# The delta rule's own part of a tile spread over two periods, with four PSUM banks for the recurrence and two for score tiles

## The chip, the cores and the metric

The kernel runs on all 8 cores of one Trainium2 chip. The batch has 16 sequences and each core computes two of them, one after the other, with no traffic between cores. The metric is the device time in microseconds (us) of the slowest core, the median of several executions. Engine names are those of the profile: PE is TensorE's matmul part and PEld its weight loads, DVE is VectorE, ACT is ScalarE, POOL is GpSimd, SP is SyncE. Each engine works through its own instruction stream strictly in the order in which the program emits it, and waits on semaphores for the others.

## The reference, cut to what matters

One decoder block over 2048 tokens of width 1024. Its middle part is two mixers side by side: sparse attention ("NSA", 8 heads of 64, in compressed, selected and window branches) and a gated delta rule ("GDN", 4 heads of 128, chunks of 64 tokens). The results are normalised, multiplied by an output matrix, and a SwiGLU layer follows. The delta rule is where the change lies:

```python
a = where(strict, (kb @ k.T) * decay, 0)          # per chunk and head
tmat = inverse(a + eye)
u = tmat @ (v * beta);  w = tmat @ (kb * exp(gc))
qk = where(incl, (q @ k.T) * decay, 0)
def step(S, ...):                                  # chunk after chunk
    v_new = u_i - w_i @ S
    o = (q_i * exp(gc_i)) @ S + qk_i @ v_new
    S = S * exp(g_last) + (k_i * exp(g_last - gc_i)).T @ v_new
```

The attention part is, for each head, branch and block of 512 queries: scores of a 128-key tile, exp, and the product with the values, summed over key tiles; then division by the row sum and a gate.

## The kernel before, in words

Each sequence passes five stages with a barrier of all engines between them: `proj`, `gproj`, `mix`, `out`, `ffn`. The change touches `mix` alone, where the two mixers are interleaved instruction by instruction.

**Attention.** `nsa_schedule` (L93) writes one fixed list of steps, `SCHED`. A step `st` is a score tile n: PE writes up to 512 columns of scores (and a mask) into bank `STB[n % NST]`, ACT takes the exp into `PT[n % 5]`. Three tiles later (`LAG`) a step `pv` multiplies `PT` with the values into one of two banks `OUTB`. A step `out` has DVE drain that bank through short dependent operations on `sm` into `tmpo`, which POOL adds to `onsa`. Steps `top` and `sel` choose the selected blocks; `sq`, `rms` and `tp` normalise and transpose a finished block of 512 tokens (ACT squares, POOL takes the root, DVE writes `onbf`, PE transposes, DVE writes `QK`). There are 576 score tiles a sequence. PE may start score tile n only when the exp of tile n - NST is done (L973).

**Delta rule.** It goes over 16 tiles of 128 tokens (two chunks each). `pre` is the tile's own part, which doesn't need the state: D (decays; ACT takes abs and exp into `Eb`, POOL multiplies into `EA` and `EQ`), K (DVE multiplies it by `EA` into X0), KQ and T (DVE writes `qkT`, `kbg`, `kdd`), XT (transpose), then the inverse by repeated squaring: at level l PE computes X, Y and M products, ACT copies X, DVE copies Y and adds M, and level l+1 needs all three. W ends it (ACT writes `wTn`). `scan` is the part that carries the state: for each chunk V (ACT copies `vnew`), O (DVE writes `osb`), D0/D1 (DVE adds POOL's `Stmp` to it twice, once into the bf16 state `Sbf` that the next V multiplies by, once into the f32 state `Sst`); at the end OQ, a norm by POOL (`osq`, `gs`, `onb`), OT (transpose) and DVE's product with `zT`.

**Order.** `mixers` (L942) walks every engine through 17 periods of 11 slots. In period p a slot emits one step of `pre(p)`, then some attention tiles, then one step of `scan(p-1)`, then some more tiles. `PRE_STEPS` and `SCAN_STEPS` (L900) say which uses of a bank fall into which slot: each squaring level has one slot and the next level the next slot; W is in slot 10 and the V that needs it in slot 0 of the next period. `SHARE` spreads the attention tiles evenly (by columns) over the half slots, up to 9 slots before the end: 33 to 40 tiles a period, 8 in the last one, none after its slot 1.

**Banks.** PSUM has 8 banks: three `STB` for score tiles, two `OUTB`, three `RECB` for all uses of the recurrence. The latter are handed out in turn in the order of emission (`REC_ORDER`), and `rec_take` makes PE wait until the reader of the use three places before is done.

Of the kernel before, what the change touches and what calls it, by code (L numbers as in the profile page):

```python
# [92 lines left out]
def nsa_schedule():  # L93
# [56 lines left out]
    steps += [("sq", 3, tq) for tq in range(4)] + [("rms", 3)]  # L150
    passing("tp", 3, 0)
    passing("tp", 3, 1)
# [3 lines left out]
def build_program(tables, learning):  # L156
# [159 lines left out]
    junk2 = al("junk2", [128, 512], BF16)  # L316
# [10 lines left out]
    Eb, MB, EA, EQ = (t4(n_, F32) for n_ in ("Eb", "MB", "EA", "EQ"))  # L327
# [12 lines left out]
    onb = t4("onb")  # L340
# [517 lines left out]
    def dve_gproj(e, s):  # L858
# [29 lines left out]
        for per_token in (nbeta, bg_all):  # L888
# [19 lines left out]
    REC_ORDER = []  # L908
# [22 lines left out]
    cols = [(step[4][5] - step[4][4] + 1) * 128 + 120 for step in SCHED if step[0] == "st"]  # L931
    SHARE, done, upto = [], 0, 0
    for half in range(2 * NSLOT * (NT + 1)):
        upto = min(sum(cols), sum(cols) * (half + 1) / (2 * (NSLOT * (NT + 1) - 9)))
        n = 0
        while done < len(cols) and sum(cols[:done + 1]) <= upto + 1:
            done += 1
            n += 1
        SHARE.append(n)
    assert done == len(cols)  # L940

    def mixers(e, s, attn, pre, scan):  # L942
# [12 lines left out]
        for _ in tiles:  # L955
            pass
# [5 lines left out]
    def pe_attn(e, s):  # L962
        for at, step in enumerate(SCHED):
            if step[0] == "st":
                if at:
                    yield
# [56 lines left out]
    def act_attn(e, s):  # L1023
        for at, step in enumerate(SCHED):
            if step[0] == "st":
                if at:
                    yield
# [6 lines left out]
            elif step[0] == "sq":  # L1034
                _, c, tq = step
                a_pool.wait_ge(e, ("sum", s, c))
                a_dve.wait_ge(e, ("cmpout", s, c))
                if c:
                    a_dve.wait_ge(e, ("onbf", s, c - 1))
                a_act.wait_ge(e)  # L1040
                act(e, junk2[:], onsa[c % 2][:, tq, :], AF.Square, accum_out=fst[:, tq:tq + 1]).then_inc(*a_act.up(("sq", s, c)))
        yield

    def dve_attn(e, s):
        nsm, nsum = 0, 0
        for at, step in enumerate(SCHED):
            if step[0] == "st" and at:
# [68 lines left out]
    def pool_attn(e, s):  # L1116
        m = 0
        for at, step in enumerate(SCHED):
            if step[0] == "st" and at:
# [27 lines left out]
    def mbuf(i, n):  # L1147
        return M1[i % NSET] if n else M0

# [3 lines left out]
    def pe_pre(e, s, i):  # L1153
# [8 lines left out]
        yield  # L1162
        b = rec_take(e, s, "K", i)
# [4 lines left out]
        yield  # L1168
        b = rec_take(e, s, "KQ", i)
# [3 lines left out]
        b = rec_take(e, s, "T", i)  # L1173
        for h in range(4):
            t = e.transpose(psb[b][:, h4(h)], gq[:, 4 + h, tsl], ident)
        t.then_inc(*r_pe.up(("T", s, i)))
# [3 lines left out]
        for h in range(4):  # L1180
            t = e.transpose(psb[b][:, h4(h)], X[0][:, h, :], ident)
        t.then_inc(*r_pe.up(("XT", s, i)))
        yield
        for l in range(6):
            o, n = l % 2, 1 - l % 2
            if l < 5:
                b = rec_take(e, s, f"X{l}", i)
                r_act.wait_ge(e, (f"X{l - 1}" if l else "Yi", s, i))
                r_dve.wait_ge(e, (f"Y{l - 1}" if l else "Xi", s, i))
                for h in range(4):  # L1190
                    m_ = mm(e, ps[b][:, h4(h)], Y[o][:, h, :], X[o][:, h, :], True, True)
                m_.then_inc(*r_pe.up((f"X{l}", s, i)))
            if l < 4:
                b = rec_take(e, s, f"Y{l}", i)
                for h in range(4):
                    m_ = mm(e, ps[b][:, h4(h)], X[o][:, h, :], Y[o][:, h, :], True, True)
                m_.then_inc(*r_pe.up((f"Y{l}", s, i)))
            if l:
                b = rec_take(e, s, f"M{l - 1}", i)
                r_act.wait_ge(e, (f"X{l - 1}", s, i))  # L1200
                r_dve.wait_ge(e, (f"M{l - 2}" if l > 1 else "Mi", s, i))
                for h in range(4):
                    m_ = mm(e, ps[b][:, h4(h)], X[o][:, h, :], mbuf(i, n)[:, h, :], True, True)
                m_.then_inc(*r_pe.up((f"M{l - 1}", s, i)))
            yield
        b = rec_take(e, s, "W", i)
        r_dve.wait_ge(e, ("M4", s, i))
        r_dve.wait_ge(e, ("kbg", s, i))
        for h in range(4):
            m_ = mm(e, ps[b][:, h4(h)], kbg[:, h, :], mbuf(i, 1)[:, h, :], True, True)  # L1210
        m_.then_inc(*r_pe.up(("W", s, i)))
        yield

    def act_pre(e, s, i):
# [5 lines left out]
        act(e, Eb[:], Eb[:], AF.Exp, scale=-1.0).then_inc(*r_act.up(("E", s, i)))  # L1220
        yield
        yield
        yield
        r_pe.wait_ge(e, ("XT", s, i))
        act(e, Y[0][:], t4v(psb[rec_bank("XT", i)]), AF.Copy).then_inc(*r_act.up(("Yi", s, i)))
        yield
        for l in range(5):
            r_pe.wait_ge(e, (f"X{l}", s, i))
            act(e, X[1 - l % 2][:], v4(rec_bank(f"X{l}", i)), AF.Copy).then_inc(*r_act.up((f"X{l}", s, i)))
            yield  # L1230
        yield
        if i >= 2:
            r_pe.wait_ge(e, ("V1", s, i - 2))
        r_pe.wait_ge(e, ("W", s, i))
        act(e, wTn[i % NSET][:], v4(rec_bank("W", i)), AF.Copy, scale=-1.0).then_inc(*r_act.up(("wTn", s, i)))
        yield

    def dve_pre(e, s, i):
        k = i % NSET
        yield  # L1240
        r_pe.wait_ge(e, ("K", s, i))
        r_pool.wait_ge(e, ("EA", s, i))
        tt(e, X[0][:], v4(rec_bank("K", i)), EA[:], ALU.mult).then_inc(*r_dve.up(("Xi", s, i)))
        yield
        r_pe.wait_ge(e, ("KQ", s, i))
        r_pool.wait_ge(e, ("EQ", s, i))
        tt(e, qkT[k][:], v4(rec_bank("KQ", i)), EQ[:], ALU.mult).then_inc(*r_dve.up(("qkT", s, i)))
# [3 lines left out]
        tt(e, kdd[k][:], pT4, b4(of_tile(egl_all, i)), ALU.mult).then_inc(*r_dve.up(("kdd", s, i)))  # L1251
        yield
        r_pe.wait_ge(e, ("XT", s, i))
        r_act.wait_ge(e, ("Yi", s, i))
        tt(e, M0[:], t4v(psb[rec_bank("XT", i)]), ident.unsqueeze(1).to_broadcast([128, 4, 128]), ALU.add).then_inc(*r_dve.up(("Mi", s, i)))
        yield
        for l in range(6):
            if l < 4:
                r_pe.wait_ge(e, (f"Y{l}", s, i))
                e.tensor_copy(out=Y[1 - l % 2][:], in_=v4(rec_bank(f"Y{l}", i))).then_inc(*r_dve.up((f"Y{l}", s, i)))  # L1260
            if l:
                r_pe.wait_ge(e, (f"M{l - 1}", s, i))
                r_dve.wait_ge(e, (f"M{l - 2}" if l > 1 else "Mi", s, i))
                tt(e, mbuf(i, l % 2)[:], v4(rec_bank(f"M{l - 1}", i)), mbuf(i, 1 - l % 2)[:], ALU.add).then_inc(*r_dve.up((f"M{l - 1}", s, i)))
            yield
        yield

    def pool_pre(e, s, i):
        k = i % NSET
        r_pool.wait_ge(e)  # L1270
        tt(e, MB[:], strict.unsqueeze(1).to_broadcast([128, 4, 128]), b4(of_tile(nbeta, i)), ALU.mult).then_inc(*r_pool.up(("MB", s, i)))
# [549 lines left out]
```

## Time and profile before

| | us |
|---|---|
| median of 3 executions | 2732.42 (2730.81 to 2734.15) |
| profiled execution | 2735.57 |
| its span on the slowest core (core 6) | 2734.0 |
| spans of the eight cores | 2714.2 to 2734.0 |
| granted TensorE clock, mean of the span | 0.93 |
| `mix` stage of the first sequence, in the span | 297.2 to 829.0 |
| `mix` stage of the second | 1651.5 to 2184.0 |

Over the whole span PE is busy 83%, DVE 54%, ACT 48% and POOL 23%. These are averages over stages that differ. In `mix` no engine is near full: its windows have to be read by themselves. The stage boundaries are where POOL clears the state (`Sst`) and where SP issues the first load of the `out` stage.

### The profile page before, as it was taken

How to read it: one execution, taken by the hardware profiler on the slowest of the kernel's cores; microseconds unless marked ns; L12 is line 12 of the kernel's file. 1: busy time of each engine (PE TensorE's matmuls, PEld its weight loads, DVE VectorE, ACT ScalarE, POOL GpSimd, SP SyncE). 2: the span in 40 equal slices, each digit the busy share in tenths (PEclk: the TensorE clock that was granted, in tenths of full speed). 3: DMA queues.
4: the chain of work that ended last, by engine and by line, in shares of the span. 5: the costliest groups of instructions: out<-in, count | busy, mean ns of one | idle time of the engine just before them, and what ended most of it. 6: DMA issues, size and time to landing. Idle time of an engine off the chain costs nothing.

```text
span 2734.0 us, 52871 instructions; the slowest of 8 cores (2714.2 to 2734.0 us)
## 1 busy us (share of the span) xinstructions
PE 2279.0 (83%) x17536; PEld 1300.8 (48%) x17716; DVE 1466.9 (54%) x2825; ACT 1316.3 (48%) x2751; POOL 628.5 (23%) x879
## 2 busy tenths in 40 slices
PE   4988667777878999999959885677778699999997
PEld 2544346565654444444435444455556444444443
DVE  5758777768665312221266786777676562222122
ACT  3868456677863211211146774577778531112111
POOL 3011133444430121010030112244345302200100
PEclk9989888999988999999978998899999799999999
DMA  7111000000008664442371110000000086744422
GB/s 168 58 20 28 1 5 6 6 6 10 6 6 239 127 115 93 113 77 47 100 168 40 24 24 2 5 6 6 9 6 6 8 266 118 116 99 98 75 52 93
DMA packets 65688, 167.51 MB, mean 61 GB/s; under 512 B 8976, under 2 KB 9104, under 8 KB 64656
## 3 DMA queue, kind: packets, MB, share of 16 engines
q0 software_dynamic: 40176, 77.85, 17.8%
q1 hardware_dynamic: 25248, 86.27, 9.4%
q8 instruction: 150, 2.46, 0.4%
q14 instruction: 114, 0.93, 0.1%
HBM read 208.37 MB, written 33.55 MB: 88 GB/s over the span
## 4 chain that ended last, share of the span: by engine, by line
PE 59%; DVE 18%; issue 10%; ACT 6%; POOL 3%; DMA 2%; DVEq 1%; ACTq 0%; POOLq 0%; SPq 0%
PE ps L399 57%; DVE s_gacc L413 4%; DVE s_gM L405 1%; DMA s_oxt<-x 1%; DVE s_sm L405 1%; ACT s_PT L402 1%; DVE s_Sst L405 1%; DVE s_gSbf L405 1%; ACT s_gacc L402 1%; DVEq L59 1%; ACT s_gxbuf L402 1%; DVE s_impsum L405 1%; DMA s_gn_xt<-x 1%; ACT s_gq L402 1%; POOL s_gEA L405 1%
## 5 line engine op out<-in xcount | busy, mean ns | idle before, releaser
L402 ACT ACTIVATE s_PT<-ps 128x512 bf16<-128x512 f32 (+3 forms) x1152 | 519.0, 502 | 215.0 <-PE ps L399 207.5
L399 PE MATMUL ps<-s_hT,s_fwgu 128*128 128x512 bf16 x2760 | 609.7, 381 | 7.2 <-DVE s_hT L405 4.2
L399 PEld LDWEIGHTS ps<-s_hT,s_fwgu 128*128 128x128 bf16 x2816 | 276.4, 98 | 339.6 <-issue 10.1
L399 PE MATMUL ps<-s_QK 96*128 96x512 bf16 (+3 forms) x1088 | 364.4, 347 | 27.3 <-ACT s_PT L402 25.5
L405 DVE TENSOR_TENSOR s_factT<-ps,s_fsgt 128x512 bf16<-128x512 f32 x176 | 121.8, 692 | 486.9 <-PE ps L399 479.5
L402 ACT ACTIVATE s_fsgt<-ps 128x512 bf16<-128x512 f32 x176 | 105.1, 597 | 485.3 <-PE ps L399 485.3
L399 PE MATMUL ps<-s_Vtok,s_PT 128*128 128x65 bf16 x3296 | 284.4, 198 | 24.7 <-DVE s_onsa L405 13.7
L399 PE MATMUL ps<-s_fwd,s_factT 128*128 128x512 bf16 x1380 | 303.1, 379 | 1.5
L399 PEld LDWEIGHTS ps<-s_Vtok,s_PT 128*128 128x128 bf16 x3296 | 218.9, 101 | 123.9 <-issue 51.0
L413 DVE SCALAR_TENSOR_TENSOR s_gacc<-s_gxbuf,s_convw,s_gacc 128x512 f32<-128x512 f32 x288 | 214.0, 750 | 55.0 <-ACT s_gacc L402 27.4
L399 PE MATMUL ps<-s_hT,s_gwb 128*128 128x512 bf16 x996 | 234.6, 383 | 8.6 <-DVE s_nbeta L409 6.8
L1439 POOL DMA_DIRECT2D s_fwgu<-wg x88 | 47.0, 534 | 762.1 <-PE ps L399 757.8
L399 PEld LDWEIGHTS ps<-s_fwd,s_factT 128*128 128x128 bf16 x1408 | 137.8, 98 | 166.1
L405 POOL TENSOR_TENSOR s_onsa<-s_onsa,s_tmpo 128x256 f32<-128x256 f32 x128 | 92.5, 723 | 436.7 <-DVE s_tmpo L405 436.7
L399 PE MATMUL ps<-s_cbf 128*128 128x128 bf16 (+1 forms) x736 | 172.4, 236 | 0.0
L402 ACT ACTIVATE s_fjunk<-s_fx3t 128x1024 bf16<-128x1024 f32 x32 | 33.8, 1056 | 254.7 <-DVE s_fx3t L405 254.7
L399 PEld LDWEIGHTS ps<-s_hT,s_gwb 128*128 128x128 bf16 x1024 | 94.9, 98 | 108.7 <-issue 11.5
L399 PEld LDWEIGHTS ps<-s_QK 96*128 96x128 bf16 x1088 | 110.1, 101 | 50.5 <-issue 39.4
L405 DVE TENSOR_TENSOR s_fx3t<-ps,s_fx2t 128x512 f32<-128x512 f32 x64 | 44.2, 691 | 157.8 <-PE ps L399 157.8
L399 PE MATMUL ps<-s_wqk,s_hT 128*128 128x512 bf16 x492 | 119.1, 393 | 1.3 <-issue 0.2
L405 DVE TENSOR_TENSOR s_gM<-ps,s_gM 128x512 bf16<-128x512 f32 x160 | 109.9, 687 | 14.8 <-PE ps L399 11.0
L402 ACT ACTIVATE s_gX<-ps 128x512 bf16<-128x512 f32 x160 | 95.9, 599 | 31.5 <-PE ps L399 30.4
(219 smaller groups left out, 3680.5 us busy)
## 6 DMA issues: line engine op xcount, KB each, us to landing
s_fwgu<-wg POOLq DMA_DIRECT2D x88, 256.0 KB, 4.7
s_fwgu<-wu POOLq DMA_DIRECT2D x88, 256.0 KB, 5.4
s_gn_xt<-x SPq DMA_DIRECT2D x32, 512.0 KB, 4.2
s_oxt<-x SPq DMA_DIRECT2D x32, 512.0 KB, 9.2
x2s<-s_ox2t SPq DMA_DIRECT2D x32, 512.0 KB, 6.7
s_fx2t<-x2s SPq DMA_DIRECT2D x32, 512.0 KB, 4.2
out<-s_fx3t SPq DMA_DIRECT2D x32, 512.0 KB, 2.9
s_fwd<-wd POOLq DMA_DIRECT2D x44, 256.0 KB, 6.7
```

The lines of the kernel that those rows point to most:

```text
L59: e.wait_ge(self.sem, v)
L399: return e.matmul(out, lhsT, rhs, start=start, stop=stop, skip_group_check=skip)
L402: return e.activation(out=out, in_=in_, func=func, **kw)
L405: return e.tensor_tensor(out=out, in0=in0, in1=in1, op=op)
L413: return e.scalar_tensor_tensor(out=out, in0=in0, scalar=scalar, in1=in1, op0=op0, op1=op1)
L1439: e.dma_start(out=wgu[rg][:], in_=wg_d[u % NFC]).then_inc(*wgu_in[rg].up((s, u), 16))
```

## The change

1. The own part of a tile takes two periods in place of one. `pre` is split into `head` (D, K, KQ, XT, squaring levels 0 and 1) in period p and `back` (levels 2 to 5, T, W) in period p+1; `scan` runs in period p+2. Each has one step every second slot, and head steps (even slots) alternate with back steps (odd slots), so a slot holds one of them as before. There are 18 periods in place of 17.
2. `STB` has two banks in place of three and `RECB` four in place of three.
3. Since two tiles are now under way, X, Y and M have two sets and `qkT` three. To make room, `kdd`, `vb` and `wTn` have one buffer in place of two (T, POOL's `vb` and W move to slots where their last reader of the tile before has been emitted: `vb` waits for V1 of the tile before), `MB` is computed in `EA`'s own buffer, and ACT's squares write to `onbf` in place of `junk2`.
4. DVE no longer writes the bf16 state; POOL copies it from `Sst` after DVE has written that, and V waits for POOL.
5. Attention steps are shared out by `room`, which is 5 less the number of recurrence uses in that half slot (D counted three times), rather than evenly, and up to four half slots before the end. At the end of `SCHED` twelve `gap` steps, each worth 720 columns in the sharing, separate the last four `sq`, the `rms` and the two `tp`, so that recurrence steps are emitted between them.

No matmul, exp or DMA is added or removed.

```diff
-    steps += [("sq", 3, tq) for tq in range(4)] + [("rms", 3)]
+    for tq in range(4):
+        steps += [("gap",), ("sq", 3, tq)]
+    steps += [("rms", 3)] + [("gap",)] * 7
     passing("tp", 3, 0)
+    steps.append(("gap",))
     passing("tp", 3, 1)
...
-    X = [t4(f"X{j}") for j in range(2)]
-    Y = [t4(f"Y{j}") for j in range(2)]
-    M0 = t4("M0")
-    M1 = [t4(f"M1_{k}") for k in range(NSET)]
-    qkT = [t4(f"qkT_{k}") for k in range(NSET)]
+    X = [[t4(f"X{j}_{k}") for j in range(2)] for k in range(2)]
+    Y = [[t4(f"Y{j}_{k}") for j in range(2)] for k in range(2)]
+    M = [[t4(f"M{j}_{k}") for j in range(2)] for k in range(2)]
+    qkT = [t4(f"qkT_{k}") for k in range(3)]
     kbg = t4("kbg")
-    kdd = [t4(f"kdd_{k}") for k in range(NSET)]
-    vb = [t4(f"vb_{k}") for k in range(NSET)]
-    wTn = [t4(f"wTn_{k}") for k in range(NSET)]
+    kdd = t4("kdd")
+    vb = t4("vb")
+    wTn = t4("wTn")
...
-    STB = [0, 1, 2]
-    OUTB = [3, 4]
-    RECB = [5, 6, 7]
+
+    STB = [0, 1]
+    OUTB = [2, 3]
+    RECB = [4, 5, 6, 7]
     NST, NREC = len(STB), len(RECB)
     SCHED, NTILES = nsa_schedule()
-    PRE_STEPS = [["D"], ["K"], ["KQ", "T"], ["XT"], ["X0", "Y0"], ["X1", "Y1", "M0"], ["X2", "Y2", "M1"], ["X3", "Y3", "M2"], ["X4", "M3"],
-                 ["M4"], ["W"]]
+    HEAD_STEPS = [["D"], [], ["K"], [], ["KQ"], [], ["XT"], [], ["X0", "Y0"], [], ["X1", "Y1", "M0"]]
+    BACK_STEPS = [[], ["X2", "Y2", "M1"], [], ["X3", "Y3", "M2"], [], ["X4", "M3"], [], ["M4", "T"], [], ["W"], []]
     SCAN_STEPS = [["V0"], ["O0"], ["D0"], [], ["V1"], ["O1"], ["D1"], ["OQ"], [], [], []]
+    NPERIOD = NT + 2
...
-    for period in range(NT + 1):
+    REC_ORDER, LOAD = [], []
+    for period in range(NPERIOD):
         for slot in range(NSLOT):
-            REC_ORDER += [(use, period) for use in PRE_STEPS[slot] if period < NT]
-            REC_ORDER += [(use, period - 1) for use in SCAN_STEPS[slot] if period]
-            if slot == 3 and period >= 2:
-                REC_ORDER.append(("OT", period - 2))
+            ahead = [(use, period) for use in HEAD_STEPS[slot] if period < NT]
+            ahead += [(use, period - 1) for use in BACK_STEPS[slot] if 1 <= period <= NT]
+            behind = [(use, period - 2) for use in SCAN_STEPS[slot] if period >= 2]
+            if slot == 3 and period >= 3:
+                behind.append(("OT", period - 3))
+            REC_ORDER += ahead + behind
+            LOAD += [len(ahead) + 2 * (("D", period) in ahead), len(behind)]
...
-    cols = [(step[4][5] - step[4][4] + 1) * 128 + 120 for step in SCHED if step[0] == "st"]
-    SHARE, done, upto = [], 0, 0
-    for half in range(2 * NSLOT * (NT + 1)):
-        upto = min(sum(cols), sum(cols) * (half + 1) / (2 * (NSLOT * (NT + 1) - 9)))
+    cols = [(step[4][5] - step[4][4] + 1) * 128 + 120 if step[0] == "st" else 720 for step in SCHED if step[0] in ("st", "gap")]
+    room = [max(1, 5 - load) for load in LOAD[:-4]] + [0] * 4
+    SHARE, done = [], 0
+    for half in range(2 * NSLOT * NPERIOD):
+        upto = sum(cols) * sum(room[:half + 1]) / sum(room)
...
-    def mixers(e, s, attn, pre, scan):
+    def mixers(e, s, attn, head, back, scan):
         tiles = attn(e, s)
-        for period in range(NT + 1):
-            ahead = pre(e, s, period) if period < NT else iter(())
-            behind = scan(e, s, period - 1) if period else iter(())
+        for period in range(NPERIOD):
+            first = head(e, s, period) if period < NT else iter(())
+            second = back(e, s, period - 1) if 1 <= period <= NT else iter(())
+            third = scan(e, s, period - 2) if period >= 2 else iter(())
             for slot in range(NSLOT):
                 half = 2 * (period * NSLOT + slot)
-                next(ahead, None)
+                next(first, None)
+                next(second, None)
                 for _ in range(SHARE[half]):
                     next(tiles)
-                next(behind, None)
+                next(third, None)
                 for _ in range(SHARE[half + 1]):
                     next(tiles)
...
+    def pe_square(e, s, i, l):
+
+        o = l % 2
+        x, y, m = X[i % 2], Y[i % 2], M[i % 2]
+        if l < 5:
+            b = rec_take(e, s, f"X{l}", i)
+            r_act.wait_ge(e, (f"X{l - 1}" if l else "Yi", s, i))
+            r_dve.wait_ge(e, (f"Y{l - 1}" if l else "Xi", s, i))
+            for h in range(4):
+                m_ = mm(e, ps[b][:, h4(h)], y[o][:, h, :], x[o][:, h, :], True, True)
+            m_.then_inc(*r_pe.up((f"X{l}", s, i)))
...
+    def pe_back(e, s, i):
+        tsl = slice(i * 128, (i + 1) * 128)
+        yield
+        for l in (2, 3, 4):
+            pe_square(e, s, i, l)
+            yield
+            yield
+        pe_square(e, s, i, 5)
+        b = rec_take(e, s, "T", i)
+        for h in range(4):
+            t = e.transpose(psb[b][:, h4(h)], gq[:, 4 + h, tsl], ident)
+        t.then_inc(*r_pe.up(("T", s, i)))
+        yield
+        yield
+        b = rec_take(e, s, "W", i)
...
+    def pool_back(e, s, i):
+        for _ in range(6):
+            yield
         if i:
-            r_dve.wait_ge(e, ("Xi", s, i - 1))
-            r_dve.wait_ge(e, ("qkT", s, i - 1))
...
+            r_pe.wait_ge(e, ("V1", s, i - 1))
+        tt(e, vb[:], vtok[:, i, :, :], b4(beta_all[:, i, :]), ALU.mult).then_inc(*r_pool.up(("vb", s, i)))
...
             if jc:
-                r_dve.wait_ge(e, ("Sbf1", s, i))
+                r_pool.wait_ge(e, ("Sbf1", s, i))
             elif i:
-                r_dve.wait_ge(e, ("Sbf0", s, i - 1))
+                r_pool.wait_ge(e, ("Sbf0", s, i - 1))
...
-            tt(e, Sbf[1 - jc][:], v4(rec_bank(f"D{jc}", i)), Stmp[:], ALU.add).then_inc(*r_dve.up((f"Sbf{1 - jc}", s, i)))
             tt(e, Sst[:], v4(rec_bank(f"D{jc}", i)), Stmp[:], ALU.add).then_inc(*r_dve.up((f"S{jc}", s, i)))
...
             tt(e, Stmp[:], Sst[:], b4(decay), ALU.mult).then_inc(*r_pool.up((f"Stmp{jc}", s, i)))
-            for _ in range(4 if jc == 0 else 3):
+            yield
+            yield
+            r_dve.wait_ge(e, (f"S{jc}", s, i))
+            e.tensor_copy(out=Sbf[1 - jc][:], in_=Sst[:]).then_inc(*r_pool.up((f"Sbf{1 - jc}", s, i)))
+            yield
+            if jc == 0:
                 yield
```

`head` and `back` of the other engines follow the same slots: ACT copies X and DVE copies Y and adds M in the slot of their matmuls, DVE writes `kbg` and `kdd` in slot 7 of the back, ACT writes `wTn` in its slot 9, POOL computes `EA` and `EQ` in slot 0 of the head.

## Rows read from the trace of the kernel before

**Rows 1.** The two mixing stages by engine, busy us (instructions), then clock and DMA.
```profile
core 6: us, PE busy (x) PEld busy (x) DVE busy (x) ACT busy (x) POOL busy (x), PEclk, DMA share, GB/s
297.20:829.00 531.80, 386.79 (x4912) 290.29 (x4928) 372.05 (x836) 354.48 (x784) 212.97 (x242) 0.89 0.04 6
1651.50:2184.00 532.50, 387.79 (x4912) 291.26 (x4928) 371.83 (x836) 354.97 (x784) 213.10 (x242) 0.88 0.04 6
```
**Rows 2.** Four stretches of the first mixing stage, columns as in rows 1.
```profile
330.00:430.00 100.00, 67.65 (x796) 51.03 (x801) 71.39 (x187) 56.97 (x133) 37.43 (x45) 0.83 0.03 4
430.00:680.00 250.00, 190.31 (x2446) 143.17 (x2453) 185.36 (x410) 177.99 (x391) 107.06 (x120) 0.91 0.04 6
680.00:780.00 100.00, 83.21 (x1151) 62.58 (x1150) 66.36 (x124) 81.64 (x176) 44.78 (x50) 0.98 0.05 7
804.00:829.00 25.00, 6.29 (x51) 4.62 (x49) 11.30 (x15) 3.48 (x9) 6.26 (x8) 0.55 0.00 1
```
**Rows 3.** PE's waits in the first mixing stage: us in total, times, longest.
```profile
PE ps L399 <- ACT s_PT L402: 15.2, 36, 1.3
PE ps L399 <- DVE s_gM L405: 14.7, 20, 3.5
PE ps L399 <- DVE s_Sst L405: 14.0, 20, 2.2
PE ps L399 <- DVE s_gY L1260: 12.5, 4, 7.9
...
PE ps L399 <- DVE s_gosb L405: 9.6, 9, 4.8
PE ps L1175 <- DVE s_gX L405: 9.1, 6, 4.6
PE ps L1181 <- DVE s_gqkT L405: 6.7, 5, 3.7
...
PE ps L399 <- ACT s_gX L402: 5.5, 14, 0.7
```
**Rows 4.** DVE's and ACT's longest waits in the same stage.
```profile
ACT s_PT L402 <- PE ps L399: 102.9, 124, 12.4
...
DVE s_gX L405 <- POOL s_gEA L405: 40.0, 11, 6.6
```
**Rows 5.** Groups by shape in the same stage: count, busy us, mean ns, idle before.
```profile
L402 ACT ACTIVATE s_PT<-ps 128x512 bf16<-128x512 f32 x312 | 174.9, 598 | 69.9 <-PE ps L399 67.9 <-remote 0.4
...
L405 POOL TENSOR_TENSOR s_Stmp<-s_Sst,s_decS 128x512 f32<-128x512 f32 x32 | 33.4, 1045 | 12.3 <-DVE s_Sst L405 12.3
...
L405 DVE TENSOR_TENSOR s_gSbf<-ps,s_Stmp 128x512 bf16<-128x512 f32 x32 | 21.9, 684 | 2.4 <-PE ps L399 2.4
...
L1397 POOL MEMSET s_gSbf<- 128x512 bf16 x1 | 0.5, 525 | 0.0
```
**Rows 6.** Timeline: a score tile, its exp, exps in a row, a hand-over to PE.
```profile
788.37 0.38 PE L399 MATMUL ps<-s_QK 96*128 96x512 bf16 x1
...
788.85 0.60 ACT L402 ACTIVATE s_PT<-ps 128x512 bf16<-128x512 f32 x1 [0.39 <-PE ps L399]
...
790.18 1.57 ACT L402 ACTIVATE s_PT<-ps 128x512 bf16<-128x512 f32 x3 [0.25 <-PE ps L399]
...
819.11 0.59 ACT L402 ACTIVATE s_gvnew<-ps 64x512 bf16<-64x512 f32 x1 [9.45 <-PE ps L399]
...
819.84 0.58 PE L399 MATMUL ps<-s_gvnew,s_gkdd 64*128 64x128 bf16 x4 [0.41 <-ACT s_gvnew L402]
```
**Rows 7.** Timeline at the end of the first mixing stage.
```profile
803.32 0.89 PE L399 MATMUL ps<-s_Vtok,s_PT 128*128 128x65 bf16 x10
...
813.78 1.86 PE L1018 MATMUL ps<-s_cbf,s_onbf 128*128 128x128 bf16 x16 [9.58 <-DVE s_onbf L405]
...
818.00 0.27 PE L399 MATMUL ps<-s_gvb,s_gM 128*128 128x128 bf16 x1 [1.28 <-DVE s_gSbf L405]
...
828.10 0.75 DVE L413 SCALAR_TENSOR_TENSOR s_zT<-ps,s_gng,s_zT 128x512 bf16<-128x512 bf16 x1 [3.64 <-PE ps L1298]
```

More of the change, by code:

```diff
@@ L963, in pe_attn @@
         for at, step in enumerate(SCHED):
+            if step[0] in ("st", "gap") and at:
+                yield
             if step[0] == "st":
-                if at:
-                    yield
                 _, n, c, g, item = step
@@ L1024, in act_attn @@
         for at, step in enumerate(SCHED):
+            if step[0] in ("st", "gap") and at:
+                yield
             if step[0] == "st":
-                if at:
-                    yield
                 _, n, c, g, item = step
@@ L1046, in dve_attn @@
         for at, step in enumerate(SCHED):
-            if step[0] == "st" and at:
+            if step[0] in ("st", "gap") and at:
                 yield
@@ L1118, in pool_attn @@
         for at, step in enumerate(SCHED):
-            if step[0] == "st" and at:
+            if step[0] in ("st", "gap") and at:
                 yield
@@ L1145, in t4v, with act_square, dve_square, pe_head @@
         return ap[:, 0:512].rearrange("p (a b) -> p a b", a=4)
-    def mbuf(i, n):
-        return M1[i % NSET] if n else M0
     def of_tile(ap, i):
         return ap[:, 4 * i:4 * i + 4]
-    def pe_pre(e, s, i):
+    def pe_square(e, s, i, l):
[8 more added lines that the diff above has]
+            m_.then_inc(*r_pe.up((f"X{l}", s, i)))
+        if l < 4:
+            b = rec_take(e, s, f"Y{l}", i)
+            for h in range(4):
+                m_ = mm(e, ps[b][:, h4(h)], x[o][:, h, :], y[o][:, h, :], True, True)
+            m_.then_inc(*r_pe.up((f"Y{l}", s, i)))
+        if l:
+            b = rec_take(e, s, f"M{l - 1}", i)
+            r_act.wait_ge(e, (f"X{l - 1}", s, i))
+            r_dve.wait_ge(e, (f"M{l - 2}" if l > 1 else "Mi", s, i))
+            for h in range(4):
+                m_ = mm(e, ps[b][:, h4(h)], x[o][:, h, :], m[1 - o][:, h, :], True, True)
+            m_.then_inc(*r_pe.up((f"M{l - 1}", s, i)))
+    def act_square(e, s, i, l):
+        if l < 5:
+            r_pe.wait_ge(e, (f"X{l}", s, i))
+            act(e, X[i % 2][1 - l % 2][:], v4(rec_bank(f"X{l}", i)), AF.Copy).then_inc(*r_act.up((f"X{l}", s, i)))
+    def dve_square(e, s, i, l):
+        m = M[i % 2]
+        if l < 4:
+            r_pe.wait_ge(e, (f"Y{l}", s, i))
+            e.tensor_copy(out=Y[i % 2][1 - l % 2][:], in_=v4(rec_bank(f"Y{l}", i))).then_inc(*r_dve.up((f"Y{l}", s, i)))
+        if l:
+            r_pe.wait_ge(e, (f"M{l - 1}", s, i))
+            r_dve.wait_ge(e, (f"M{l - 2}" if l > 1 else "Mi", s, i))
+            tt(e, m[l % 2][:], v4(rec_bank(f"M{l - 1}", i)), m[1 - l % 2][:], ALU.add).then_inc(*r_dve.up((f"M{l - 1}", s, i)))
+    def pe_head(e, s, i):
         tsl = slice(i * 128, (i + 1) * 128)
@@ L1180, in pe_pre, with act_head @@
         for h in range(4):
-            t = e.transpose(psb[b][:, h4(h)], X[0][:, h, :], ident)
+            t = e.transpose(psb[b][:, h4(h)], X[i % 2][0][:, h, :], ident)
         t.then_inc(*r_pe.up(("XT", s, i)))
         yield
[L1184 to L1211, printed above, removed]
-        yield
-    def act_pre(e, s, i):
+        yield
+        pe_square(e, s, i, 0)
+        yield
+        yield
+        pe_square(e, s, i, 1)
+        yield
+    def act_head(e, s, i):
         if i:
@@ L1220, in act_pre, with dve_head @@
         act(e, Eb[:], Eb[:], AF.Exp, scale=-1.0).then_inc(*r_act.up(("E", s, i)))
+        for _ in range(6):
+            yield
+        r_pe.wait_ge(e, ("XT", s, i))
+        act(e, Y[i % 2][0][:], t4v(psb[rec_bank("XT", i)]), AF.Copy).then_inc(*r_act.up(("Yi", s, i)))
         yield
+        yield
+        act_square(e, s, i, 0)
+        yield
+        yield
+        act_square(e, s, i, 1)
+        yield
+    def dve_head(e, s, i):
+        yield
+        yield
+        r_pe.wait_ge(e, ("K", s, i))
+        r_pool.wait_ge(e, ("EA", s, i))
+        tt(e, X[i % 2][0][:], v4(rec_bank("K", i)), EA[:], ALU.mult).then_inc(*r_dve.up(("Xi", s, i)))
+        yield
+        yield
+        r_pe.wait_ge(e, ("KQ", s, i))
+        r_pool.wait_ge(e, ("EQ", s, i))
+        tt(e, qkT[i % 3][:], v4(rec_bank("KQ", i)), EQ[:], ALU.mult).then_inc(*r_dve.up(("qkT", s, i)))
         yield
@@ new lines, in dve_head, with pool_head @@
+        dve_square(e, s, i, 0)
+        yield
+        yield
+        dve_square(e, s, i, 1)
+        yield
+    def pool_head(e, s, i):
+        if i:
+            r_dve.wait_ge(e, ("Xi", s, i - 1))
+        r_pool.wait_ge(e)
+        tt(e, EA[:], strict.unsqueeze(1).to_broadcast([128, 4, 128]), b4(of_tile(nbeta, i)), ALU.mult).then_inc(*r_pool.up(("MB", s, i)))
+        r_act.wait_ge(e, ("E", s, i))
+        if i:
+            r_dve.wait_ge(e, ("qkT", s, i - 1))
+        r_pool.wait_ge(e)
+        tt(e, EA[:], Eb[:], EA[:], ALU.mult).then_inc(*r_pool.up(("EA", s, i)))
+        tt(e, EQ[:], Eb[:], incl.unsqueeze(1).to_broadcast([128, 4, 128]), ALU.mult).then_inc(*r_pool.up(("EQ", s, i)))
+        for _ in range(11):
+            yield
@@ new lines, in pe_back @@
+    def pe_back(e, s, i):
+        tsl = slice(i * 128, (i + 1) * 128)
+        yield
+        for l in (2, 3, 4):
+            pe_square(e, s, i, l)
+            yield
+            yield
+        pe_square(e, s, i, 5)
+        b = rec_take(e, s, "T", i)
+        for h in range(4):
+            t = e.transpose(psb[b][:, h4(h)], gq[:, 4 + h, tsl], ident)
+        t.then_inc(*r_pe.up(("T", s, i)))
+        yield
+        yield
+        b = rec_take(e, s, "W", i)
+        r_dve.wait_ge(e, ("M4", s, i))
+        r_dve.wait_ge(e, ("kbg", s, i))
+        for h in range(4):
+            m_ = mm(e, ps[b][:, h4(h)], kbg[:, h, :], M[i % 2][1][:, h, :], True, True)
+        m_.then_inc(*r_pe.up(("W", s, i)))
+        yield
+        yield
@@ L1230, in act_pre, with act_back @@
+    def act_back(e, s, i):
+        yield
+        for l in (2, 3, 4):
+            act_square(e, s, i, l)
+            yield
             yield
         yield
-        if i >= 2:
-            r_pe.wait_ge(e, ("V1", s, i - 2))
+        yield
+        if i:
+            r_pe.wait_ge(e, ("V1", s, i - 1))
         r_pe.wait_ge(e, ("W", s, i))
-        act(e, wTn[i % NSET][:], v4(rec_bank("W", i)), AF.Copy, scale=-1.0).then_inc(*r_act.up(("wTn", s, i)))
+        act(e, wTn[:], v4(rec_bank("W", i)), AF.Copy, scale=-1.0).then_inc(*r_act.up(("wTn", s, i)))
@@ L1236, in act_pre, with dve_back @@
         yield
-    def dve_pre(e, s, i):
-        k = i % NSET
         yield
-        r_pe.wait_ge(e, ("K", s, i))
-        r_pool.wait_ge(e, ("EA", s, i))
-        tt(e, X[0][:], v4(rec_bank("K", i)), EA[:], ALU.mult).then_inc(*r_dve.up(("Xi", s, i)))
+    def dve_back(e, s, i):
         yield
-        r_pe.wait_ge(e, ("KQ", s, i))
-        r_pool.wait_ge(e, ("EQ", s, i))
-        tt(e, qkT[k][:], v4(rec_bank("KQ", i)), EQ[:], ALU.mult).then_inc(*r_dve.up(("qkT", s, i)))
+        for l in (2, 3, 4):
+            dve_square(e, s, i, l)
+            yield
+            yield
+        dve_square(e, s, i, 5)
@@ L1288, in pool_pre @@
             e.dma_start(out=wo[:, kc, :], in_=wout_d[:, kc * 1024:(kc + 1) * 1024]).then_inc(*wo_in.up(s, 16))
-        for _ in range(8):
+        for _ in range(5):
             yield
@@ L1326, in pe_scan @@
             for h in range(4):
-                m_ = mm(e, ps[b][:, h4(h)], kdd[k][rows, h, :], vnew[rows, h, :], True, True)
+                m_ = mm(e, ps[b][:, h4(h)], kdd[rows, h, :], vnew[rows, h, :], True, True)
             m_.then_inc(*r_pe.up((f"D{jc}", s, i)))
```

72 lines of the change are left out of this document (22 added, 50 removed).

## The prediction

> **What bounds the kernel now.** I read the cores first: their spans lie within 20 us of each other, so the slowest is not a special case. Then the windows by stage, since the change touches the mixing stage alone. The two mixing stages take 531.8 and 532.5 us [rows 1]; the other 1670 us of the 2734.0 us span keep their instructions, and I leave them as they are. Within the stage PE is busy 387 us (73%), DVE 372 (70%), ACT 354 (67%), POOL 213 (40%). No engine bounds the stage: three in-order queues wait for each other.
>
> The stretches show that this is not one regime [rows 2]. From 330 to 430 us DVE is the fullest, 71.4 of 100 us, with 187 instructions, many of them the short dependent ones of `out` and `top`. From 680 to 780 us ACT is busy 81.6 and PE 83.2 of 100, at a clock of 0.98: that is as dense as this program gets. Between them, 430 to 680, all three stand near 72 to 76%. From 804 to 829 us nothing is busy: 6.3 us of PE in 25.
>
> PE's waits then say for whom [rows 3]. Seven kinds belong to the recurrence: gM 14.7, Sst 14.0, gY 12.5, gosb 9.6, gX by DVE 9.1, qkT 6.7, gX by ACT 5.5, together 72.1 us. Sst and gosb aren't operands of the products that wait for them; they are the last readers of a bank that `rec_take` wants back. The wait for exps, which a third score bank keeps low, is 15.2 us. On DVE's side 40.0 us pass in 11 waits for POOL's `EA` before K's product, and ACT waits 102.9 us for score tiles, mostly while PE stands at a recurrence step [rows 4].
>
> **The change part by part**, per mixing stage.
>
> *Two slots between dependent steps, four banks.* A slot lasts 531.8 / 187 = 2.84 us now. A squaring level needs PE's products, a copy by ACT or two operations by DVE of about 0.69 us, and the queue ahead of them; it has one slot and will have two, of 2.4 us or so each. K follows D by two slots, so `EA` gets 5 us for ACT's two and POOL's two operations. With 28 uses a period and four banks, the use whose reader must be done lies about one and a half slots back rather than one. I went through the ring for one full period: no use waits any more for a reader emitted in its own slot (O1 now takes the bank of KQ, D0 that of Y2 one slot before). So the 72.1 us should largely go. From both sides: at best all of it, −72; at worst only a quarter, −18, because six of the seven kinds name DVE (66.6 us), and a DVE that is behind stays behind however far apart the steps are. I take three quarters, −54. The reason is the dense stretch: there PE lacks 17 us in 100 with the old order, so waits of this kind are not inherent, but where DVE is fullest part of them must stay. What is late next is ACT and DVE themselves: 354 us of ACT at the 82% of the dense stretch is 433 us, so the sum below stays above that bound.
>
> *DVE no longer casts the state; POOL copies it.* This takes 32 operations of 684 ns, 21.9 us, off DVE [rows 5]. It is worth something only where DVE is the fullest. There, in 100 us, about 5 of them fall (3.4 us): −3. At best all 22 count, at worst nothing. On POOL a copy of 128x512 isn't in the trace; a memset of that size takes 0.53 us and a product 1.05 us, and I take the upper, since it reads f32 as `Stmp` does. That is 33 us more on a POOL with 319 us free, so its total is hidden. Its latency isn't hidden by itself: the state now goes D, DVE 0.68, POOL 1.05 and two hand-overs, 0.14 us each by the one at 819.84 [rows 6], some 1.3 us later than now. V1 comes two slots (5 us) after D0, V0 five slots after D1: covered, with over 2 us left. If POOL is behind (slot 0 gives it `EA` twice, `EQ` and `Stmp`, 4.5 us in a row), PE waits at V, and the score tiles queued behind it wait too, with ACT behind them. At worst 1 us on each of 16 V1, +16; I take 0. The single `vb`, `wTn` and `kdd` wait for V1 or D1 emitted at least one slot before: nothing, as long as V1 is on time. SP issues nothing in this stage; POOL's 8 loads of the output matrix move with `vb` to slot 6, and have until the next stage.
>
> *Two score banks.* A bank is held from the score matmul's start to its exp 0.48 us, through the exp 0.60, and 0.14 for the hand-over: 1.22 us [rows 6]. Three banks give a tile every 0.41 us, two every 0.61. ACT's own pitch in a run of three is (1.57 − 0.60) / 2 = 0.485 us. So within a run of full tiles ACT was the limit and now the ring is, by 0.125 us a tile. But runs are short: 576 tiles over 396 half slots are 1.5 tiles between two recurrence blocks, and ACT has copies of its own (0.6 us) to fill the gap with. I charge twice the present wait, +8 (that is, 15.2 us becomes 23). At best 0, at worst 576 full deficits (a rival below).
>
> *The end.* From the last value product at 803.3 to the last write at 828.9 it takes 25 us, because PE stands 9.6 us at the transposes of `onbf` with D0 and V1 of the last tile queued behind them; from V1 (818.0) to the end it is 11 us [rows 7]. After the change the last score tile is emitted in slot 4 of the last period, just before V1, and twelve gaps let the recurrence pass between the closing steps. The end is then the longer of V1's 11 us and the closing chain, which is some 13 us now: 14 with the two interleaved. −11; at worst −6 if the gaps only stretch it.
>
> *The extra period* adds no instruction. Its 11 slots thin out the others: by the sharing weights a full period holds 29 to 34 tiles in place of 33 to 37. Cost 0.
>
> Sum per stage: −54 − 3 + 8 − 11 = −60, from 532 to 472 us. Two stages: −120. The profiled execution took 2735.6 us (1.6 around the span) and becomes 2615.6; it lies 3.2 us above the median shown, so the forecast is **2612 us**. A second way gives the same: the three engines' densest stretch as a measure. 330 to 430 gains 12% at most (DVE's 71 us plus its gaps can't be packed much tighter), 430 to 680 about 13% if it reaches the density of 680 to 780, the dense stretch nothing, the end 11 us: 12 + 33 + 0 + 11 = 56.
>
> **The rivals.**
>
> *A. As above*, chance 0.62. Its own range is 2556 to 2660: at the good end −72, −5 for the casts, −11 and no ring cost, −88 a stage; at the other −33, −11 and +8, −36 a stage.
>
> *B. DVE's backlog only moves* (0.20). For it: six of the seven waits name DVE, and the order on DVE is as rigid as before. Against it: 40 us of DVE's idle time end at `EA`, which is distance and not load. Then only the casts (−22) and the end (−11) count: −33 a stage, 2732.4 − 66 = 2666 us.
>
> *C. The score ring decides* (0.14); slower. Place: PE's wait for the exp of tile n − 2. If every tile pays its deficit, that is 312 full tiles (count in rows 5) by 0.125 = 39 us. For the 264 narrower ones exp is shorter but the way from matmul to exp and back hardly is; I estimate 0.23 each, 61. Together +100 against −68 of gains: +32 a stage, 2732 + 64 = 2796 us. It decides from 68 / 576 = 0.12 us a tile. For it: ACT already waits 102.9 us for tiles [rows 4]. Against it: such a deficit needs runs of tiles with nothing else in ACT's queue, and most halves hold one or two.
>
> This is also where a rule of the Trainium skill stands against the change. In the row, the clock is 0.83 where PE is busy 68% and 0.98 where it is busy 83% [rows 2], so short stalls already cost clock. "TensorE: Matmul & The Clock Gate", section "A second HAM failure mode: psum-queue depth-cycling", says that a PE which idles briefly between groups as it cycles through PSUM banks makes the clock fall and recover again and again, and pays in throughput. By that rule more hand-overs per tile would cost beyond the 0.125 us, an argument for C's price and not for its chance; by the row alone, a fuller PE would raise the clock.
>
> *D. No difference* (0.04): the low ends meet, −18 for the recurrence and −6 for the end against +8 for the ring and +16 for POOL's copy arriving late, 0 a stage.
>
> **How the numbers follow.** A measurement of this kernel can tell about 0.2% (5.5 us) from no change. Faster is A and B, 0.82; same is D, 0.04; slower is C, 0.14. The range reaches from A's lower end with a little more for a rise of the clock, 2545, past B to 2700; C lies outside with its 14%, and little more is left out below.
>
> **What would show it.** Right: mixing stages of 470 us, PE busy over 80% of them, the seven recurrence waits below 25 us, DVE's wait for `EA` below 10, the end from last value product to last write 14 us, PE's wait for `PT` below 30. B: waits for gM, gY or Sst still over 40 us and DVE over 78% busy. C: PE's wait for `PT` of 80 us or more, and ACT's for PE still about 100. Wrong in its state step: a new wait of PE for POOL's `Sbf` above 5 us. Wrong altogether: a stage over 532 us without a long `PT` wait.

## The result, and the profile after

The changed kernel takes 2698.4 us against 2732.4 us, a ratio of 0.9876 [0.9854, 0.9899] (in square brackets stand 95% intervals): 34 us faster, where 120 were forecast. Now and then the chip runs an execution in a slower state; counting the one such execution on each side the medians are 2699.3 and 2733.3 us, and all times and ratios below leave such executions out. The profiled execution has a span of 2698.7 us on its slowest core, core 1.

First the mixing stages, with the columns of [rows 1] and, for the first stage, the dense stretch of [rows 2]:

```profile
core 1: us, PE busy (x) PEld busy (x) DVE busy (x) ACT busy (x) POOL busy (x), PEclk, DMA share, GB/s
299.30:814.50 515.20, 398.24 (x4928) 295.39 (x4928) 349.87 (x804) 365.36 (x784) 235.20 (x274) 0.90 0.04 6
...
680.00:780.00 100.00, 85.90 (x1189) 65.01 (x1186) 65.35 (x124) 86.12 (x181) 52.63 (x62) 1.00 0.07 10
...
1636.70:2152.30 515.60, 396.18 (x4928) 293.57 (x4928) 350.89 (x804) 364.99 (x784) 235.17 (x274) 0.91 0.04 6
```

The stages went from 531.8 and 532.5 us to 515.2 and 515.6, which is the whole gain: 17 us each where 60 were forecast. DVE's busy time fell by the 22 us of its casts. But PE's and ACT's rose by 11 us each though they issue the same operations. Busy time is the union of overlapping operations; an exp that starts 0.12 us before the one ahead of it ends adds less to it than one that starts alone. More busy time for the same work fits PE and ACT running in shorter pieces, each waiting for the other: counted from the timelines, ACT's work in the stage falls into 356 stretches without a gap of over 20 ns in place of 279, PE's into 243 in place of 211.

PE's waits in the first stage, beside [rows 3]:

```profile
PE ps L400 <- ACT s_PT L403: 44.5, 123, 1.5
...
PE ps L400 <- DVE s_gM L406: 7.7, 5, 2.4
...
PE ps L400 <- DVE s_gY L1192: 5.4, 2, 4.8
...
PE ps L400 <- DVE s_gX L406: 4.8, 3, 4.0
...
PE ps L400 <- DVE s_gqkT L406: 2.7, 2, 2.2
...
PE ps L400 <- DVE s_Sst L406: 1.2, 1, 1.2
PE ps L1365 <- DVE s_Sst L406: 1.0, 3, 0.5
PE ps L1304 <- DVE s_gosb L406: 0.3, 1, 0.3
```

The recurrence's waits fell from 72.1 to 23.1 us, by 49. In their place the wait for exps rose from 15.2 us in 36 waits to 44.5 in 123, by 29. The long waits went and many short ones came (0.36 us each). Add the 11 us of busy time, and 40 of the 49 are gone again.

Three other lines answer to the prediction's steps, from the waits of ACT and DVE and the groups by shape (columns as in [rows 5]):

```profile
ACT s_PT L403 <- PE ps L400: 96.6, 159, 11.3
...
DVE s_gX L406 <- POOL s_gEQ L406: 0.8, 2, 0.4
...
L1479 POOL CAST s_gSbf<-s_Sst 128x512 bf16<-128x512 f32 x32 | 19.5, 609 | 47.1 <-DVE s_Sst L406 47.1
```

DVE no longer waits 40.0 us for `EA` [rows 4]. POOL's copy takes 0.61 us, and no wait of PE for it stands in the list. ACT still waits 97 us for score tiles (103 before).

The end of the stage, on PE, beside [rows 7]:

```profile
795.67 0.27 PE L400 MATMUL ps<-s_QK 96*128 96x256 bf16 x1 [0.27 <-ACT s_PT L403]
...
796.16 0.87 PE L400 MATMUL ps<-s_Vtok,s_PT 128*128 128x65 bf16 x10
797.12 0.22 PE L400 MATMUL ps<-s_gvb,s_gM 128*128 128x128 bf16 x1
...
806.78 1.86 PE L1027 MATMUL ps<-s_cbf,s_onbf 128*128 128x128 bf16 x16 [7.51 <-DVE s_onbf L406]
812.87 0.58 PE L1365 MATMUL ps<-s_cbf,s_onb 128*128 128x128 bf16 x4 [4.23 <-POOL s_onb L406]
```

From the last value products (796.2) to the end of DVE's last write (814.3) it is 18 us in place of 25. The recurrence now gets through before the transposes of `onbf`, but PE still waits 7.5 us for them, and POOL's `onb` comes 4 us after them. The first row shows the new kind of wait: a narrow score tile that stands 0.27 us for the exp two tiles back.

### The profile page after: what moved, and what is told of

The parts are those of the page before. It is cut to its first block, busy times and chain, and to the rows that moved or that the text cites. A ratio compares the mean times of both kernels' runs of the same rounds, so it can differ in the third digit from the quotient of the medians.

```text
span 2698.7 us, 53125 instructions; the slowest of 8 cores (2681.1 to 2698.7 us)
## 1 busy us (share of the span) xinstructions
PE 2307.1 (85%) x17716; PEld 1307.6 (48%) x17716; DVE 1422.6 (53%) x2761; ACT 1337.5 (50%) x2751; POOL 673.3 (25%) x943
## 4 chain that ended last, share of the span: by engine, by line
PE 65%; DVE 12%; ACT 10%; issue 9%; DMA 2%; POOL 1%; DVEq 1%; ACTq 0%; SPq 0%; POOLq 0%
PE ps L400 62%; ACT s_PT L403 5%; DVE s_gacc L414 5%; ACT s_gacc L403 1%; ACT s_gxbuf L403 1%; ACT s_gX L403 1%; DMA s_gn_xt<-x 1%; DMA s_oxt<-x 1%; ACT s_gq L403 1%; DVE s_selb L411 1%; DVE s_impsum L406 1%; DVEq L59 1%; DVE s_sm L406 1%; DVE s_nhn L410 1%; PE ps L527 1%
## 5 line engine op out<-in xcount | busy, mean ns | idle before, releaser
L403 ACT ACTIVATE s_PT<-ps 128x512 bf16<-128x512 f32 (+3 forms) x1152 | 542.3, 500 | 211.5 <-PE ps L400 193.8
L400 PE MATMUL ps<-s_QK 96*128 96x512 bf16 (+3 forms) x1088 | 372.2, 346 | 99.5 <-ACT s_PT L403 88.0
L400 PE MATMUL ps<-s_Vtok,s_PT 128*128 128x65 bf16 x3296 | 287.0, 198 | 15.2 <-DVE s_onsa L406 11.9
L400 PE MATMUL ps<-s_cbf 128*128 128x128 bf16 (+1 forms) x768 | 191.3, 250 | 0.0
L1192 DVE CAST s_gY<-ps 128x512 bf16<-128x512 f32 x128 | 87.8, 686 | 64.5 <-PE ps L400 64.0
```

What stands on the lines that cost most here:

```text
L400: return e.matmul(out, lhsT, rhs, start=start, stop=stop, skip_group_check=skip)
L403: return e.activation(out=out, in_=in_, func=func, **kw)
L1192: e.tensor_copy(out=Y[i % 2][1 - l % 2][:], in_=v4(rec_bank(f"Y{l}", i))).then_inc(*r_dve.up((f"Y{l}", s, i)))
```

## The experiments

Each kernel was timed beside the kernel before, on the same chip. Theory R is what the trace suggests: the two-bank score ring eats the gain. Theory Q is its rival: the fourth recurrence bank is the gain, and the waits for exps only fill time that is free.

**1. The new order with the old banks.**

```diff
-    STB = [0, 1]
-    OUTB = [2, 3]
-    RECB = [4, 5, 6, 7]
+    STB = [0, 1, 2]
+    OUTB = [3, 4]
+    RECB = [5, 6, 7]
```

> The changed kernel with the banks of before: three for score tiles, two for outputs, three for the recurrence. Everything else stays as changed. Theory R (the two-bank score ring eats the gain: PE's wait for exps went from 15.2 to 44.5 us a stage, and PE's work broke into shorter runs): those waits fall back below 20 us a stage, some bank waits of the recurrence return (up to 10 us a stage), and the kernel takes 2630 to 2670 us, clearly below the changed kernel's 2699. Rival Q (the fourth recurrence bank is what removed the recurrence's waits, and the waits for exps only show that PE has caught up with ACT): the waits for Sst and gosb return at 20 us a stage or more and the time is 2700 us or above.

Measured: 2677.9 us, ratio 0.9797 [0.9781, 0.9812], 21 us faster than the change. The stage takes 503.8 us. The columns of [rows 1] and its waits on PE:

```profile
298.50:802.30 503.80, 381.83 (x4911) 287.98 (x4928) 352.12 (x804) 353.85 (x784) 235.26 (x274) 0.91 0.04 6
...
PE ps L400 <- ACT s_gvnew L403: 8.7, 13, 0.9
...
PE ps L400 <- ACT s_gX L403: 7.8, 14, 1.1
PE ps L400 <- ACT s_PT L403: 7.4, 16, 1.2
...
PE ps L400 <- DVE s_gkdd L406: 7.0, 11, 0.7
...
PE ps L400 <- DVE s_Sst L406: 6.4, 12, 1.4
```

The wait for exps is 7.4 us, and the busy times of PE and ACT are back at 382 and 354. The bank waits return, more of them than the 10 us that R allowed: `vnew`, gX by ACT, `kdd` and Sst are 30 us here and 5 in the changed kernel. So two large effects work against each other, and the time missed R's range by 8 us.

**2. The old order with the new banks**: the same three lines exchanged the other way in the kernel before.

> The kernel before with only its banks changed: two for score tiles, four for the recurrence, old order. Theory R: PE's wait for exps rises by some 30 us a stage; against it the bank waits of the recurrence go (Sst 14.0 and gosb 9.6 us of before at most), so 2740 to 2790 us, not faster than before. Rival Q: the fourth bank is the gain, 2733 us or less, down to 2700.

Measured: ratio 1.0125 [1.0092, 1.0157], 34 us slower than the kernel before by the ratio. Its executions scatter from 2753 to 2774 us, so the sign is firmer than the size. PE's wait for exps is 45.6 us there, as in the changed kernel. In the old order too the fourth bank brings less than the third score bank costs. Q falls.

**3. One recurrence bank less in the new order**, `RECB = [4, 5, 6]`, bank 7 unused.

> The changed kernel with three recurrence banks in place of four, so one bank lies unused: two for score tiles, two for outputs, three for the recurrence. With the changed kernel (2699) it prices the fourth recurrence bank in the new order, with the kernel that has three and three (2678) the third score bank. Theory R: the score ring costs more than the 21 us that both together show: 2720 to 2740 us, PE's wait for exps at 40 us a stage or more. Rival Q: PE's wait for exps fills whatever time is free, so the fourth recurrence bank is worth nothing and this takes 2695 to 2705 us.

Measured: 2747.0 us, ratio 1.0053 [1.0037, 1.007], 7 us above R's range. PE's wait for exps is 43.9 us in 129 waits. This gives the table of the new order:

| score banks / recurrence banks | us | first mixing stage, us |
|---|---|---|
| 3 / 3 | 2678 | 503.8 |
| 2 / 4 (the change) | 2698 | 515.2 |
| 2 / 3 | 2747 | 538.6 |

At three recurrence banks the third score bank is worth 69 us, and at two score banks the fourth recurrence bank 49 us. Three and four cannot be had: with the two output banks that makes nine of eight. So what the third score bank is worth beside four recurrence banks isn't shown.

**4. Is it the bank, or the lead that it gives?** The kernel of experiment 1, with three score banks, but

```diff
-                if n >= NST:
-                    a_act.wait_ge(e, ("exp", s, n - NST))
+                if n >= 2:
+                    a_act.wait_ge(e, ("exp", s, n - 2))
```

> The new order with banks 3/2/3 (2678 us), but PE waits before score tile n for the exp of tile n-2 rather than n-3, so the third score bank is there and the lead that it gives is not. Theory R (what the two-bank kernels lose is the lead of PE over ACT): the time of the kernel with two score banks and three recurrence banks, 2740 to 2750 us, with PE's wait for exps at 40 us a stage. Rival (the lead costs little; the two-bank kernels lose by how the banks themselves are shared between engines): below 2700 us.

Measured: ratio 1.0082 [1.0048, 1.0115]; its executions took 2745 to 2770 us, 2750 in the median. R's range was 2740 to 2750.

```profile
PE ps L400 <- ACT s_PT L403: 43.6, 126, 1.5
```

It is experiment 3's time within the intervals, and the profiled stage is experiment 3's too: 538.2 against 538.6 us, with nearly the same wait for exps. One stricter wait takes away all that the third bank gives. The cost is the lead of PE over ACT, one tile of it.

**5. The state's cast back on DVE.**

```diff
+            tt(e, Sbf[1 - jc][:], v4(rec_bank(f"D{jc}", i)), Stmp[:], ALU.add).then_inc(*r_dve.up((f"Sbf{1 - jc}", s, i)))
             tt(e, Sst[:], v4(rec_bank(f"D{jc}", i)), Stmp[:], ALU.add).then_inc(*r_dve.up((f"S{jc}", s, i)))
...
-            r_dve.wait_ge(e, (f"S{jc}", s, i))
-            e.tensor_copy(out=Sbf[1 - jc][:], in_=Sst[:]).then_inc(*r_pool.up((f"Sbf{1 - jc}", s, i)))
```

> The changed kernel with DVE writing the bf16 state again and no copy by POOL. If DVE isn't the bound of the changed stage (it waits 32 us for PE before the Y copies), this costs 0 to 10 us: 2699 to 2709. If DVE's load decides, all 21.9 us a stage come back: 2740 us. If POOL's copy in the state chain costs more than it brings, below 2697 us.

Measured: 2714.1 us, ratio 0.993 [0.9913, 0.9948]: 15 us slower than the change, above the 0 to 10 of the first case and well short of the second. That is about a third of the 21.9 us of DVE time a stage. PE's wait at L1365 for DVE's `Sst` grows with it, from 1.0 us in 3 waits to 6.8 in 12. L1365 is OT, which in the four-bank ring takes the bank of D0, and DVE now reads that bank twice before it gives it back. That the whole 7.5 us a stage comes this way isn't shown.

**6. Even sharing and no gaps, then even sharing with gaps.** The first has the old `SCHED` end and the old formula for `upto`, with `NPERIOD`; the second changes one line of the change:

```diff
-    room = [max(1, 5 - load) for load in LOAD[:-4]] + [0] * 4
+    room = [1 for load in LOAD[:-4]] + [0] * 4
```

> The changed kernel without the gap steps and with the attention tiles shared evenly up to 9 slots before the end, as before. The end of a stage fell from 25 to 17.5 us from the last score tile on; if that is owed to the gaps and the sharing, this takes 2710 to 2720 us, with the end back at 25 us. Rival: the sharing by room makes lumps of three tiles which the two-bank ring handles badly, and even sharing is as fast or faster, 2690 to 2699.

> The changed kernel with its gap steps but equal room in all half slots. If the gaps at the end are what the sharing part is worth, 2700 to 2706 us; if it is the lighter load next to recurrence blocks and in the first periods, 2715 to 2725 us.

Measured: ratio 0.9983 [0.9971, 0.9996] for the first, 2727 to 2729 us, nearly all of the gain lost and slower than either case had it, and 2713.3 us, 0.9932 [0.9916, 0.9949], for the second. So the weighting by room is worth some 15 us, and the gaps with the later end of the tiles some 14. I had given the weighting nothing. The second run lies 2 us below the case "lighter load next to recurrence blocks" and 7 above the other.

**7. The old order with the sharing and POOL's copy alone**, banks 3/2/3: those two parts of the diff put into the kernel before.

> The kernel before (one period for a tile's own part, banks 3/2/3) with two parts of the change alone: POOL copies the state, and the tiles are shared by room with gap steps at the end. Theory S (spreading over two periods is worth little, since the two other parts were worth 15 and 28 us in the changed kernel): 2685 to 2700 us. Rival T (the spread is the main gain and the others only pay once it is there): 2715 us or above, with the waits for gM, Sst and EA as in the kernel before.

Measured: 2716.8 us, ratio 0.9943 [0.9929, 0.9958], just above the point where T begins. The waits for gY, gM and `EA` are still there; only the one for Sst fell, from 14.0 to 5.6 us:

```profile
PE ps L402 <- DVE s_gY L1266: 16.6, 14, 3.7
PE ps L402 <- DVE s_gM L408: 15.9, 25, 3.8
...
DVE s_gX L408 <- POOL s_gEA L408: 33.1, 12, 6.0
```

In the old order these parts give 15 us, against 29 (experiment 6) and 15 (experiment 5) in the changed kernel: they are worth more once the spread is there. With experiment 1 the spread over two periods, with the buffers that it needs, gives another 39 (2717 to 2678). Theory S falls.

**8. Fewer collisions in the three-bank ring.** From experiment 1: O in the slot of its V, OT in slot 8, with the steps of PE and DVE moved to match. In experiment 1's ring O0 and OT want a bank from a reader in their own slot; here no use does.

```diff
-    SCAN_STEPS = [["V0"], ["O0"], ["D0"], [], ["V1"], ["O1"], ["D1"], ["OQ"], [], [], []]
+    SCAN_STEPS = [["V0", "O0"], [], ["D0"], [], ["V1", "O1"], [], ["D1"], ["OQ"], [], [], []]
...
-            if slot == 3 and period >= 3:
+            if slot == 8 and period >= 3:
```

> The changed kernel with banks 3/2/3 and another placing in the ring: O is issued in the slot of its V, and the transposes OT in slot 8 in place of 3, so that hardly any use wants a bank from a reader in its own slot. In the 3/3 kernel the waits of PE for vnew, gX by ACT, kdd, Sst and qkT, which are such readers, sum to some 30 us a stage. If they are real costs, half of them go: 2650 to 2665 us. If PE is bound by ACT and DVE anyway, 2673 to 2680 us. If V and O in one lump delay the exps behind them, above 2680.

Measured: 2673.7 us, ratio 0.9785 [0.9771, 0.98]. That is inside the case in which PE is bound by ACT and DVE anyway. Its interval overlaps that of experiment 1, so the reordering itself isn't shown to gain. Of the waits that it aimed at only the one for gX by ACT went: `kdd` and Sst stay at 6.8 and 6.4 us, and `vnew` rose from 8.7 to 13.7. It has the lowest time of the study and beats both the kernel before and the change.

**9. A steeper weighting**, `4 - load` in experiment 8's kernel.

> The kernel with banks 3/2/3 and V with O (2674 us), with room 4 less the load in place of 5 less the load, so that blocks of three products get one tile's room and free half slots four. Going from equal room to 5 less the load was worth some 16 us in the changed kernel. If tiles are best kept away from recurrence blocks altogether, 2655 to 2670 us; if the optimum is passed and lumps of three and four tiles starve the recurrence, 2675 to 2690 us.

Measured: 2689.4 us, ratio 0.9836 [0.9821, 0.985], 14 us slower than experiment 8 by the ratios. The optimum is passed; 5 less the load beat the even room in the changed kernel and 4 less the load here.

## Why the prediction was wrong, point by point

The direction was right and the size was not: 34 us in place of 120. The experiments let each term of the sum be set against a measured one, over both stages. The measured terms follow one path from the old kernel to the new one (experiments 7, 1, 3, the change) and so add up by construction; another path would share the same 34 us out otherwise, as the parts of experiment 7 show.

| step | forecast, us | measured, us | by |
|---|---|---|---|
| distance and fourth recurrence bank | −108 | −39 − 49 = −88 | experiments 7 to 1, 3 to the change |
| POOL's copy, sharing and gaps | −6 − 22 = −28 | −15 | experiment 7 |
| two score banks | +16 | +69 | experiments 1 to 3 |
| sum | −120 | −34 | −34 measured |

*The distance and the fourth bank* came out near their forecast on this path, the fourth bank's 49 us measured beside two score banks only. Three quarters of the 72.1 us of waits were to go; 68% went (72.1 to 23.1 us), and `EA`'s 40 us with them. That every use of the four-bank ring would find a reader outside its own slot held: the waits for Sst and gosb are 2.5 us.

*The two score banks* are the step that failed. Its mechanism was written down with the right numbers: 1.22 us a bank, 0.61 us a tile in place of 0.41, ACT's pitch 0.485. Its price was not worked out from them but scaled from the existing wait, +8 a stage. (The prediction says twice the wait, but 15.2 to 23 us is one and a half times; twice would have been +15, still far off.) It measured 34.5 us a stage at three recurrence banks, 0.06 us for each of 576 tiles, half of the 0.12 at which rival C would have decided. The reasoning for the low price was that runs are short (1.5 tiles between two recurrence blocks) and that ACT has other work in the gaps. It misses what a third bank does when runs are short. It lets PE pass on to the recurrence block while ACT is still up to three tiles back. With two banks PE meets ACT's pace before the block; experiment 4 shows that this lead is all that is lost. The lead feeds the other engines: from experiment 1 to experiment 3 PE's wait for exps rose from 7.4 to 43.9 us, ACT's for score tiles from 97.8 to 116.2, and DVE's for PE before its Y copies from 25.0 to 37.3. Nor did the charge hold anything for the runs being broken up: between the same two experiments the busy time grew by 18 us on PE and by 14 on ACT.

The trace of before held a better measure. I have since paired each of its 576 score matmuls in the first stage with the end of the exp two tiles back, from the instruction times of the timeline: 238 had started before that end, by 82 us in sum. With a hand-over of 0.14 us each, that is 115 us of starts that two banks forbid. Not all of it is on the path: +8 was 7% of it and 34.5 is 30%. The same count in experiment 1, from which the 34.5 is measured, gives 269 starts and 84 us. The 30% is this kernel's alone.

*POOL's copy.* Its price lay between the two bounds, 0.61 us; I took 1.05. It stayed hidden, as said. Its worth was put at 3 us a stage because DVE is the fullest engine in one stretch only. In the changed kernel it was worth 7.5 (experiment 5): a third of 21.9 us, not a seventh. DVE's time can count also where DVE isn't the fullest, since PE waits for single operations of it, as OT for D0's bank in experiment 5.

*The end.* Forecast 14 us, measured 18. The twelve gaps put recurrence steps in front of the closing transposes, but PE waits 7.5 us before these, and `onb`'s transpose comes after both. The gain of 7 us a stage matches the 14 us of the gaps in experiment 6.

*The sharing by room* was taken as free and neutral; it is worth 15 us in the changed kernel. It wasn't examined in the prediction beyond the count of tiles a period.

*The second way of summing*, by the density of the best stretch, agreed with the first only because it too left the score ring out: it took the density of a stretch that ran with three score banks. Two estimates that share the omitted term don't check each other.

*The rivals.* B fell: the waits for gM and gY went from 27.2 to 13.1 us together, and 39 us came from distance alone with no bank moved. C named the right place and was the nearest to the truth of the mechanism, but the full deficit on every tile, 100 us a stage, is three times what is paid. The clock didn't fall with more hand-overs: with 123 waits for exps in place of 36 the granted clock of the stage is 0.90 against 0.89, and in the dense stretch 1.00 against 0.98. So the rule of the Trainium skill that was weighed with C ("TensorE: Matmul & The Clock Gate", section "A second HAM failure mode: psum-queue depth-cycling", that short idling between groups costs clock) isn't borne out here.

What stays open: how the 69 us of the lead divide between ACT standing idle and DVE and POOL being fed late; no run holds one of them fixed. Experiments 3 and 4 also differ by 8 us by their ratios, inside their intervals, and by 3 us by their medians.

## What to carry to other kernels

When a change takes a buffer from one ring to give it to another, price both rings in the same way. For the ring that loses one, take from the trace how often, and by how much, the producer now starts before the event that it would have to wait for; the wait that it shows today says nothing of that. A ring's cycle time below the consumer's pace doesn't make its last buffer idle: in a stream shared with other work the buffer is lead, and the lead feeds the other engines. And when an order and a resource split come in one change, try the order with the old split first: here it was the better kernel (2678 against 2698 us).

## What the runs showed of the hardware that was not expected

POOL's cast of 128x512 from f32 to bf16, with one input, took 609 ns, against 1040 ns for its product of the same size, with two; DVE's addition from PSUM, whose place the cast took, needed 684 ns. And the same instructions on the same data had 382 us of PE busy time a stage with three score banks (experiment 1) and 398 with two, ACT's 354 and 365, so a busy time compared between two kernels contains how their operations overlap.
